# Where the token of a fetched expert row's dot lies: packed sample rows moved from SBUF to PSUM, in turns with the last prompt rows

## What was changed

The tokens of all 160 dots of the u table now lie in banks 4 and 5 of PSUM. At the end of chunk 57, once the first 64 rows are done, ScalarE copies the packed sample tokens over the prompt tokens there; the 32 packed rows are due from chunk 58 on. The SBUF buffer of the packed tokens is then loaded with the prompt tokens again, and at the end of chunk 81, once the packed rows are done, ScalarE copies these back for the last 64 rows, due from chunk 82 on. The times at which rows are due move a little to fit.

```diff
--- before.py
+++ after.py
@@ -2054,8 +2054,11 @@
     ROW_LEAD = 2
     EARLY_AT = {n: 1 for n in (2, 3, 4, 5, 6, 8, 9, 11, 12, 13)} | {n: 1 for n in range(14, 28)}
     assert sum(EARLY_AT.values()) + 7 == PRE
-    row_due = ([0] * PRE + [30 + i * 52 / 68 for i in range(68)]
-               + [82 + i * 36 / (U_END - PRE - 68) for i in range(U_END - PRE - 68)]
+    PACK_AT, H3_AT = 57, 81
+    LAST3 = HALF3 + NSP
+    row_due = ([0] * PRE + [30 + i * 25 / (HALF3 - PRE) for i in range(HALF3 - PRE)]
+               + [PACK_AT + 1 + i * 21 / NSP for i in range(NSP)]
+               + [H3_AT + 1 + i * 36 / (U_END - LAST3) for i in range(U_END - LAST3)]
                + [124 + i for i in range(4)] + [NCH + 3 + i * 115 / (ALL - U_END - 4) for i in range(ALL - U_END - 4)])
 
     def rows_due(n):
@@ -2161,6 +2164,10 @@
                     gs = slice(NG // NPIECE * i, NG // NPIECE * (i + 1))
                     sp.dma_start(io.gates[gs, :, b * TB * GJ:(b + 1) * TB * GJ].rearrange("g p x -> p g x"),
                                  gbuf[b % 2][:, gs, :, :].rearrange("p g t j -> p g (t j)")).then_inc(g_sent[b % 2], 16)
+                if n == PACK_AT + 2:
+
+                    sp.wait_ge(h3_ready, 2)
+                    sp.dma_start(hp[:, :], io.h_rows[TD:TP, :]).then_inc(h3_in, 16)
                 if n == V_AT:
                     sp.wait_ge(topk_done, 1)
                     load_v(0)
@@ -2498,6 +2505,14 @@
                         chosen_copy(t)
                 for q in quads(n):
                     gate_copy(q)
+                if n == PACK_AT:
+                    act.wait_ge(hp_in, 16 * 4)
+                    act.wait_ge(rows_done, HALF3)
+                    act.copy(ps[:, 4:6, :], hp[:, :].rearrange("p (a b) -> p a b", a=2)).then_inc(h3_ready, 1)
+                if n == H3_AT:
+                    act.wait_ge(h3_in, 32)
+                    act.wait_ge(rows_done, LAST3)
+                    act.copy(ps[:, 4:6, :], hp[:, :].rearrange("p (a b) -> p a b", a=2)).then_inc(h3_ready, 1)
                 if n == GP_AT:
                     act.wait_ge(rows_done, HALF3 + NSP)
                     act.activation(gls[:, NS3:NSL], hid[:, NS3:NSL], ACT.Gelu).then_inc(gls_done, 1)
@@ -2631,9 +2646,10 @@
                     if i == 0:
                         dve.wait_ge(h3_ready, 1)
                     if i == HALF3:
-                        dve.wait_ge(hp_in, 16 * 4)
-                    token = ps[:, 4:6, :] if c < NS3 else hp[:, :].rearrange("p (a b) -> p a b", a=2)
-                    dve.tensor_tensor_reduce(out=row, in0=row, in1=token, scale=1.0, scalar=0.0, op0=ALU.mult,
+                        dve.wait_ge(h3_ready, 2)
+                    if i == LAST3:
+                        dve.wait_ge(h3_ready, 3)
+                    dve.tensor_tensor_reduce(out=row, in0=row, in1=ps[:, 4:6, :], scale=1.0, scalar=0.0, op0=ALU.mult,
                                              op1=ALU.add, accum_out=hid[:, c:c + 1]).then_inc(rows_done, 1)
                     return
                 dve.wait_ge(rows_done, i)
```

## The program it belongs to

```python
def one(xb):                                   # peer_ffn, a block of tokens
    q = (xb @ peer_wq).reshape(P_TBLOCK, P_HEADS, 2, P_DHALF)
    s = jnp.einsum('tpcd,pckd->tpck', q, peer_keys)
    s1, i1 = lax.top_k(s[:, :, 0], P_TOPK)
    s2, i2 = lax.top_k(s[:, :, 1], P_TOPK)
    ...
    top_s, j = lax.top_k(cand, P_TOPK)         # cand: all sums s1 + s2
    eidx = jnp.take_along_axis(cidx, j, axis=-1)
    gate = jax.nn.softmax(top_s, axis=-1)
    u = peer_u[eidx]
    v = peer_v[eidx]
    act = jax.nn.gelu(jnp.einsum('td,tpkd->tpk', xb, u), approximate=False)
    return jnp.einsum('tpk,tpkd->td', (gate * act).astype(v.dtype), v)
```

## Baseline

| | |
|---|---|
| time, median of 3 runs (lowest to highest) | 2286.38 us (2281.14 to 2287.59) |
| the profiled execution's own time | 2284.68 us |
| its span | 2283.0 us |
| mean granted clock | 0.975 |
| TensorE matmul busy | 2162.7 us (95%) |
| VectorE busy | 1491.6 us (65%) |
| ScalarE busy | 979.0 us (43%) |
| GpSimd busy | 917.5 us (40%) |
| chain that ended last, by engine | PE 45%, DVE 9%, DMA 4%, ACT 1% |

### Profiler output for the unedited kernel

The page is one execution under the profiler, slowest core; times in us unless marked ns, Lnnn a source line. Parts: engine busy times, 40 slices in busy tenths (PEclk is TensorE's granted clock), DMA queues, the critical chain, the costliest instruction groups (busy, mean ns, idle before and its releaser), DMA issues.

```text
span 2283.0 us, 33881 instructions
## 1 busy us (share of the span) xinstructions
PE 2162.7 (95%) x13162; PEld 1881.2 (82%) x13162; DVE 1491.6 (65%) x3051; ACT 979.0 (43%) x1743; POOL 917.5 (40%) x608
## 2 busy tenths in 40 slices
PE   7999999988998999899989998899999999999998
PEld 7798988766565974899989998899898787888886
DVE  3334232345777424377999779976627889988896
ACT  2122322222777210333336665576543555455452
POOL 1000232311110000337877676687665555655530
PEclk9999999997999999999999999999999999999999
DMA  5234333346001523226878997999999999999993
GB/s 203 81 133 113 104 118 101 125 165 162 23 2 54 191 94 131 85 66 209 289 267 290 303 304 258 303 342 349 370 317 338 371 397 370 396 389 389 381 364 125
DMA packets 190231, 518.02 MB, mean 227 GB/s; under 512 B 15684, under 2 KB 85432, under 8 KB 185336
## 3 DMA queue, kind: packets, MB, share of 16 engines
q1 hardware_dynamic: 138648, 330.28, 41.0%
q0 software_dynamic: 50848, 184.53, 22.3%
q10 hardware_dynamic: 576, 1.05, 0.1%
HBM read 446.18 MB, written 73.75 MB: 228 GB/s over the span
## 4 chain that ended last, share of the span: by engine, by line
PE 45%; DVE 9%; DMA 4%; ACT 1%; issue 1%; SPq 0%; POOL 0%; DVEq 0%; ACTq 0%
PE ps_e L2318 22%; PE ps_e L2289 5%; PE ps_e L2290 5%; PE ps_e L2293 5%; DMA u_raw<-in_peer_uT 3%; DVE row L2636 3%; PE ps_e L2310 2%; PE ps_e L2341 2%; PE ps_e L2346 1%; PE ps_e L2347 1%; PE ps_e L2350 1%; DMA e_gate<-gate_tables 1%; PE ps_e L2278 1%; DVE one_a L2621 1%; DVE one_b L2621 1%
## 5 line engine op out<-in xcount | busy, mean ns | idle before, releaser
L2233 POOL DMA_INDIRECT row<-in_peer_v,sparse_idx x160 | 267.9, 1674 | 225.9 <-DVE y L2644 163.1
L2289 PE MATMUL ps_e<-hTh,u_hi 128*128 128x384 f32 x1024 | 356.6, 348 | 0.0
L2240 POOL TENSOR_TENSOR u_lo<-u_raw,u_hi 128x1024 fp32r<-128x1024 f32 x128 | 316.8, 2476 | 96.5 <-ACT u_hi L2387 94.0
L2290 PE MATMUL ps_e<-hTl,u_hi 128*128 128x384 f32 x1024 | 348.6, 340 | 0.0
L2318 PE MATMUL ps_e<-v_hi,w_hi 128*128 128x512 f32 x768 | 243.9, 399 | 6.6 <-DVE v_lo L2664 5.4
L2318 PE MATMUL ps_e<-v_lo,w_hi 128*128 128x512 f32 x768 | 241.5, 395 | 0.0
L2318 PE MATMUL ps_e<-v_hi,w_lo 128*128 128x512 f32 x768 | 241.4, 395 | 0.0
L2664 DVE TENSOR_TENSOR v_lo<-v_raw,v_hi 128x1024 fp32r<-128x1024 f32 x128 | 161.2, 1262 | 95.3 <-ACT v_hi L2426 92.6
L2293 PE MATMUL ps_e<-hTh,u_lo 128*128 128x384 f32 x1024 | 201.0, 338 | 0.5 <-POOL u_lo L2240 0.5
L2233 POOL DMA_INDIRECT row<-in_peer_u,sparse_idx x150 | 157.0, 1047 | 103.8 <-DVE sparse_hid L2636 80.8
L2289 PEld LDWEIGHTS ps_e<-hTh,u_hi 128*128 128x128 f32 x1024 | 195.7, 191 | 0.0
(11 more groups left out here) (511 smaller groups left out, 4632.9 us busy)
## 6 DMA issues: line engine op xcount, KB each, us to landing
u_raw<-in_peer_uT SPq DMA_DIRECT2D x128, 512.0 KB
v_raw<-in_peer_v SPq DMA_DIRECT2D x32, 2048.0 KB, 10.7
hidden_gelu<-gelu_out SPq DMA_DIRECT2D x64, 384.0 KB
gate_tables<-g_buf SPq DMA_DIRECT2D x48, 512.0 KB
e_gate<-gate_tables SPq DMA_DIRECT2D x32, 768.0 KB, 13.4
gelu_in<-hidden_gelu SPq DMA_DIRECT2D x32, 768.0 KB
w_raw<-in_w_tiles SPq DMA_DIRECT2D x45, 512.0 KB, 3.5
gw_raw<-in_merge_tiles SPq DMA_DIRECT2D x16, 512.0 KB, 4.3
```

The source lines that it names most:

```text
L2233: pool.indirect_dma_start(out=row[:, :], out_offset=None, in_=io.peer_u if i < U_END else io.peer_v, in_offset=bass.IndirectOffsetOnAxis(a ...
L2240: pool.tensor_tensor(u_lo[:, n % UB, :, :], u_raw[:, n % UB, :, :], u_hi[:, n % UB, :, :].bitcast(F32), ALU.subtract).then_inc(ul_done, 1)
L2289: pe.matmul(ps[:, n % 2, 0:TD], u_hi[:, n % UB, dc, :], hTh[:, dc, :], start=(dc == 0), stop=False)
L2290: pe.matmul(ps[:, n % 2, 0:TD], u_hi[:, n % UB, dc, :], hTl[:, dc, :], start=False, stop=False)
```

## Measured

Run time stayed within half a per cent, down by 0.47%.

| | before | after |
|---|---|---|
| device time, median of 10 runs (lowest to highest) | 2285.31 us (2279.82 to 2288.3) | 2274.26 us (2265.97 to 2279.59) |
| ratio to before, 95% interval | | 0.9953 (0.9938 to 0.9967) |
| the profiled execution: own time, span, clock | 2284.68, 2283.0 us, 0.975 | 2277.08, 2274.2 us, 0.978 |

The kernel is 11 us (0.5%) faster. The page of the kernel after: span, busy time of the engines, and the chain that ended last.

A forecast was written before the change was run, and what follows sets the result against it. Prediction: VectorE sets the pace for a while where experts' hidden values are computed, TensorE bounds what follows. At most 23 us to win, less 6 us of stalls, gives 17 us off: 2269 us, range 2260 to 2281 us.

The forecast's parts named there:

- the mechanism: Where experts' hidden values are computed, VectorE and GpSimd get in each other's way at SBUF, at VectorE's expense; the change removes that.
- the step on what follows: After the stretch where VectorE sets the pace, the rest is bound by TensorE and just starts earlier; no loss priced there.
- About 28 us of VectorE time set free: The 32 packed rows' dots fall from 2.10 to 1.21 us each, about 28 us of VectorE.
- At most 23 us to win, 6 us of them left as stalls: From 1300 to 1500 us: 18.5 us TensorE idle, some 5 us granted clock; 6 us of stalls stay, 17 us off.
- some 95%: VectorE's expected load over the chunks concerned without the 28 us; the ground for leaving 6 us of stalls.
- The two hand-overs of the PSUM banks by ScalarE's copies: Two copies of about 1 us; VectorE loses its lead at each; if drained, about 10 us per chunk of waiting, 2292 us.

## Afterwards

### Why the prediction was nearly right

The forecast was 2269 us, within 2260 to 2281 us; measured were 2274.26 us, against 2285.31 before. The direction and the mechanism held; the gain is 11 us where 17 were expected, and the step on what follows failed. In what comes now a packed dot is VectorE's dot of a fetched expert row with the packed sample tokens, 32 in all; a piece is GpSimd's subtraction for the low part of one chunk of the u table; a chunk is one of the 128 steps in which TensorE goes through that table.

- **Main cause: the packed dots no longer wait for GpSimd.** Before, they took 2.10 us on average and up to 3.63 us, with both operands in SBUF; those that met no piece took 1.21 to 1.22 us. With only the place of the token changed (it read other data in PSUM), the kernel took 2272.0 us against 2286.14. With the tokens left in SBUF and GpSimd's pieces cut into quarters, it took 2271.57 us, and the longest packed dot 1.86 us. So it is the waiting, and not the SBUF operand itself, that costs. The Trainium skill, "SBUF — State Buffer", section "Who interferes with whom", says that a VectorE instruction with two SBUF inputs contends with a GpSimd instruction that reads SBUF, under an exclusive lock; the trace agrees: with two SBUF inputs dots took up to 3.63 us, with one input in PSUM 1.21 us on average beside the same GpSimd work, and none over 1.22.
- **About 28 us of VectorE time set free**: right. All dots take 1.21 us now, and VectorE's dots of the u table's fetched rows fell from 207.9 to 179.0 us, by 28.9. VectorE's busy time as a whole fell by 22.9 us only: the small operations that turn the ranking's places into row numbers took 132.4 us, 126.2 before.
- **At most 23 us to win, 6 us of them left as stalls**: a little too much. In chunks 59 to 82, where most packed rows stand, the change won 14.2 us (144.8 to 130.7). TensorE's idle time there fell from 18.5 to 7.4 us, and its busy time for the same work from 126.3 to 123.2 us, with the granted clock at 0.99 and not 0.95. So some 7 us of stalls were left, not 6, and the clock gave 3 us, not 5. VectorE was 92% busy there (119.8 of 130.7 us), where the forecast took some 95%, for which it shows no row; before it was 99%. What is left is one stop of 4.7 us at the ranking of the second token tile, whose small operations wait for GpSimd as before, and one of 2.2 us ahead of it. The timeline of after, VectorE and GpSimd:

```profile
1365.36 1.65 DVE L2574 CAST placef<-idx 128x64 f32<-128x64 uint32 x1
...
1367.60 0.20 DVE L2578 TENSOR_SCALAR part<-part 128x64 uint32<-128x64 uint32 x1
1367.83 0.24 DVE L2579 CAST placef<-part 128x64 f32<-128x64 uint32 x1
...
1368.92 2.88 DVE L2583 TENSOR_SCALAR partf<-partf 128x64 f32<-128x64 f32 x1
```

```profile
1364.53 2.42 POOL L2247 TENSOR_TENSOR u_lo<-u_raw,u_hi 128x1024 fp32r<-128x1024 f32 x1
...
1369.33 2.41 POOL L2247 TENSOR_TENSOR u_lo<-u_raw,u_hi 128x1024 fp32r<-128x1024 f32 x1
```

  A cast of 64 numbers per partition, 0.24 us a moment later, takes 1.65 us and ends at 1367.01 us, just after GpSimd's piece (1366.95). An operation with a scalar on as many numbers, 0.20 us at 1367.60 us, takes 2.88 us at 1368.92 us and ends at 1371.80 us, just after the next piece (1371.74).
- **The two hand-overs of the PSUM banks by ScalarE's copies**, priced at little: right. Each copy took 1.02 us; VectorE waited for the second one, 3.8 us, while TensorE stayed busy 99.85 of the 100 us around it. The instructions of h_pack after, and who waited:

```profile
L2511 ACT COPY ps_e<-h_pack x1: 1023/1023/1023, 1338.5 to 1338.5; 128x1024 f32<-128x1024 f32 x1
L2170 SPq DMA_DIRECT2D h_pack<-h_rows x1: 1790/1790/1790, 1348.5 to 1348.5; - x1
L2515 ACT COPY ps_e<-h_pack x1: 1022/1022/1022, 1474.1 to 1474.1; 128x1024 f32<-128x1024 f32 x1
...
  DVE row L2652: 3.8, 1
```

- **"What follows is bound by TensorE and just starts earlier"**: this step failed. Chunks 90 to 113 took 137.7 us after and 131.9 before. ScalarE's waits from 1530 to 1660 us before and after, where the high part of u waits for its load:

```profile
ACT u_hi L2387 <- DMA u_raw<-in_peer_uT: 17.2, 10, 5.8
```

```profile
ACT u_hi L2394 <- DMA u_raw<-in_peer_uT: 20.3, 8, 7.6
```

  Behind that wait stand the one-hots in ScalarE's order, and TensorE waits for these: 12.1 us there after, 7.5 before. Taken over chunks 90 to 113 themselves, TensorE's wait is 10.3 to 12.1 us in the three profiles with the new timetable of the rows and 6.1 to 7.9 us in the four with the old one; ScalarE's wait for the loads is 16.9 to 20.9 and 10.6 to 15.6 us. The forecast left the new timetable of the rows unpriced, though it puts 64 rows where 61 stood in the last 36 chunks. With the tokens in SBUF the timetable alone made the kernel 13 us slower (2299.36 against 2286.14). With them in PSUM, the change with the old timetable took 2271.82 us and the change itself 2276.36 us on the same chip; the intervals of their ratios to before overlap, but the change itself was the slower in 62 of 72 pairs of executions. In every profile with the new timetable chunks 90 to 113 took 137.1 to 137.7 us, in every one with the old 129.6 to 133.8. So some 6 us of the gain were given back in these chunks, and it goes with the timetable; how three more rows do that to the u loads was not shown. The 4.0 us lost between chunks 28 and 59 are not explained either: kernels with the old timetable range from 173.3 to 177.0 us there. In the profile of after TensorE waits 3.5 us longer for the one-hots there (6.7 us, 3.2 before), in the second profile of the same kernel 1.6 us (4.8).

### What to carry to other kernels

Where VectorE and GpSimd both stream from SBUF, look at the longest instruction of a group and not only its mean: 3.6 us beside 1.2 us, each ending just after a GpSimd piece, is waiting. Here moving one operand to PSUM took it away, and cutting GpSimd's pieces cut it down, to 1.5 us on average. A change of place that also moves the schedule is two changes: time each alone, since the schedule that cost 13 us with the tokens in SBUF cost some 4 us with them in PSUM. When an engine is relieved, follow the chunks behind it as well; a transfer that was hidden until then can take part of the gain.

### What was not expected of the hardware

- With the new timetable alone, one VectorE dot with two SBUF operands did not get in between GpSimd pieces that followed each other: it waited for four of them, 10.24 us in all (GpSimd 9.43 us). That is no rule: with the pieces cut into quarters, 18 dots did get in between two pieces that followed each other, ended 1.08 to 1.17 us after the first, and the second took 1.70 to 1.81 us.
- A dot that began 0.11 us ahead of GpSimd's piece still waited for it (3.58 us), as did five more of 0.11 to 0.13 us ahead, while one 0.48 us ahead did not (1.21 us), and there GpSimd's piece took 2.96 us in place of 2.39. The timeline of before, for that case:

```profile
1320.79 1.21 DVE L2636 CUSTOM_DVE_ANT_0 row<-row,h_pack 128x1024 f32<-128x1024 f32 x1
1321.27 2.96 POOL L2240 TENSOR_TENSOR u_lo<-u_raw,u_hi 128x1024 fp32r<-128x1024 f32 x1 [0.78 <-ACT u_hi L2387]
```

- Cutting GpSimd's piece of 1024 columns (2.40 us) into four of 256 made pieces of 0.99 us on average (0.71 to 0.76 us for most, up to 1.81 us where one waited for a dot), and TensorE then waited 7.6 us for the low part of u.
